# An eight-core decoder layer: squares of x into their own buffer and ahead of the evictions, and a first tile begun with 256 tokens

### What does this kernel compute?

```python
def _rms_norm(x, w):
    xf = x.astype(jnp.float32)
    r = lax.rsqrt(jnp.mean(xf * xf, axis=-1, keepdims=True) + EPS)
    return (xf * r).astype(x.dtype) * w.astype(x.dtype)

    xn = _rms_norm(h, norm_w)                    # h: tokens x 1024
    p = jnp.einsum('ntd,de->nte', xn, w_in)      # w_in: 1024 x 8704
    q, k, v, z_a, b, c, hc, z_b, g_a, g_b = jnp.split(p, _split_points(), axis=-1)
    ...
    u = jnp.where(valid[None, :, None], c * hc, 0)
    u_ext = jnp.concatenate([conv_prefix.astype(u.dtype), u], axis=1)
    o_b = b * _causal_conv(u_ext, conv_w)
    br_b = jnp.einsum('nte,ed->ntd', o_b * jax.nn.silu(z_b), w_proj_b)
```

### Which lines change?

The squares get two buffers of their own (xsq), and drop two of their waits; in ScalarE's order the square of unit i+2 now stands in front of the eviction of unit i, from i = 2 on. A new event "H" multiplies the first 256 tokens of the first 512-token item (item 1, chunk 0), for c ahead of the transposes of x 5, for h and z_b behind them; the groups of item 1 for these three then do only the other 256 tokens.

```diff
@@ -108,7 +108,12 @@
         conv(k, e)
         if (k, e) in after:
             x = after[k, e]
+            if x == 5:
+                add("H", 0)
             add("X", x)
+            if x == 5:
+                add("H", 1)
+                add("H", 2)
             if x == 3:
                 plan += [("W", ch) for ch in range(4, RING)]
             if x in (10, 14):
@@ -299,6 +304,7 @@
         xbuf = [sb("xbuf%d" % i, 80384 + 4096 * i, [128, D]) for i in range(4)]
         xnb = [sb("xnb%d" % i, 96768 + 2048 * i, [128, D], BF16) for i in range(2)]
         nwb = sb("nwb", 100864, [128, D])
+        xsq = [sb("xsq%d" % i, R2 + 29696 + 2048 * i, [128, D], BF16) for i in range(2)]
 
         cbuf = sb("cbuf", R1, [128, 520])
         ybuf = sb("ybuf", R1 + 2080, [128, 512])
@@ -509,6 +515,14 @@
                     for k in range(8):
                         ins = e.transpose(out=tp[:, k, :], in_=xnb[i % 2][:, k * 128:(k + 1) * 128], identity=ident[:])
                     ins.then_inc(s_xtr, 1)
+                elif ev[0] == "H":
+
+                    ty = ev[1]
+                    e.wait_ge(s_xev, 4)
+                    e.wait_ge((s_cev, s_u, s_g)[ty], 1)
+                    for kk in range(8):
+                        e.matmul(bank(conv_bank(1, ty))[:, 0:256], lhsT=ring[ty][:, kk, :], rhs=xnT[:, kk, 0:256],
+                                 start=(kk == 0), stop=(kk == 7))
                 elif ev[0] == "B" and ev[1] < NB:
                     _, k, ty = ev
                     j, t = ITEMS[k]
@@ -528,9 +542,10 @@
                     elif k > 0:
                         e.wait_ge((s_cev, s_u, s_g, s_y3)[ty], k)
                     width = wh if ty < 2 else w
-                    o = bank(conv_bank(k, ty))[:, 0:width]
+                    h0 = 256 if k == 1 and ty < 3 else 0
+                    o = bank(conv_bank(k, ty))[:, h0:width]
                     for kk in range(8):
-                        ins = e.matmul(o, lhsT=ring[ch % RING][:, kk, :], rhs=xnT[:, kk, c0:c0 + width],
+                        ins = e.matmul(o, lhsT=ring[ch % RING][:, kk, :], rhs=xnT[:, kk, c0 + h0:c0 + width],
                                        start=(kk == 0), stop=(kk == 7))
                     ins.then_inc(s_b[ty], 1)
                 elif ev[0] == "Q":
@@ -696,10 +711,8 @@
             def square_x(i):
                 e.wait_ge(d_x[i % 4], 16 * (i // 4 + 1))
                 if i >= 2:
-                    e.wait_ge(s_xtr, i - 1)
-                    e.wait_ge(s_xn, i - 1)
                     e.wait_ge(s_xrt, i - 1)
-                e.activation(out=xnb[i % 2][:], in_=xbuf[i % 4][:], func=AF.Square, scale=1.0 / 32,
+                e.activation(out=xsq[i % 2][:], in_=xbuf[i % 4][:], func=AF.Square, scale=1.0 / 32,
                              accum_out=ssx[i % 2][:]).then_inc(s_xsq, 1)
 
             e.preload_act_table_set("silu_and_others")
@@ -708,12 +721,13 @@
             for ev in plan:
                 if ev[0] == "X":
                     i = ev[1]
+                    if 2 <= i < NX - 2:
+                        square_x(i + 2)
                     e.wait_ge(s_xtr, i + 1)
                     e.copy(out=xnT[:, :, ucol(XU[i])], in_=bank_bf(XT_BANK[i % 2], 8)).then_inc(s_xev, 1)
                     if i == 1:
                         square_x(2)
-                    if 1 <= i < NX - 2:
-                        square_x(i + 2)
+                        square_x(3)
                 elif ev[0] == "B" and ev[1] < NB and ev[2] == 0:
                     k = ev[1]
                     j, t = ITEMS[k]
```

### Where does the old version spend its time?

One profiled execution on the slowest core, in us unless ns is written; L12 is line 12 of the kernel. 1 busy time (PEld: TensorE's weight loads), 2 busy tenths in 40 slices (PEclk: granted clock), 3 DMA queues, 4 the chain that ended last, 5 costly groups with the idle time before them and its releaser, 6 DMA issues.

```text
span 811.1 us, 15020 instructions; the slowest of 8 cores (803.4 to 811.1 us)
## 1 busy us (share of the span) xinstructions
PE 750.1 (92%) x4720; PEld 386.2 (48%) x4804; DVE 498.9 (62%) x823; ACT 313.4 (39%) x629; POOL 94.4 (12%) x193
## 2 busy tenths in 40 slices
PE   1789999999899998999999999997799999999998
PEld 1444454454444444456555566664344444444443
DVE  1466577889989999955887676677332233332433
ACT  3556454454444444445555455454111111111000
POOL 2212235010101001100000111111111111100000
PEclk9999999999999999999999999999899999999999
DMA  9847651192627525680323544455553339510983
GB/s 199 211 119 171 110 86 31 33 155 48 107 51 117 83 57 97 92 124 9 53 41 60 72 73 79 73 78 73 95 82 48 50 45 185 117 25 5 338 288 149
DMA packets 72622, 79.66 MB, mean 98 GB/s; under 512 B 47648, under 2 KB 48288, under 8 KB 71904
## 3 DMA queue, kind: packets, MB, share of 16 engines
q0 software_dynamic: 17968, 35.32, 28.8%
q1 hardware_dynamic: 54576, 43.37, 20.7%
HBM read 93.78 MB, written 13.51 MB: 132 GB/s over the span
## 4 chain that ended last, share of the span: by engine, by line
PE 74%; DVE 11%; issue 6%; ACT 4%; DMA 3%; DVEq 1%; POOL 0%; ACTq 0%; SPq 0%; POOLq 0%
PE p_pair L673 26%; PE p_pair L533 20%; PE p_pair L690 7%; PE p_pair L550 7%; PE p_pair L593 6%; PE p_pair L574 2%; DVE s_tCS L1088 2%; PE p_pair L634 2%; DMA s_oT<-s_onb 2%; PE p_pair L623 2%; DVE s_qb L1108 1%; DVE s_qr L1073 1%; DMA s_xbuf<-xin 1%; PE p_pair L510 1%; DVE s_xnb L852 1%
## 5 line engine op out<-in xcount | busy, mean ns | idle before, releaser
L533 PE MATMUL p_pair<-s_xnT,s_ring 128*128 128x512 bf16 (+2 forms) x1243 | 255.6, 356 | 15.0 <-DVE s_gbuf L905 4.2
L533 PEld LDWEIGHTS p_pair<-s_xnT,s_ring 128*128 128x128 bf16 x1280 | 118.1, 101 | 136.7 <-issue 25.1
L673 PE MATMUL p_pair<-s_xnT,s_ring 128*128 128x512 bf16 x494 | 118.1, 379 | 0.9
L550 PE MATMUL p_pair<-s_wqkv,s_xnT 128*128 128x512 bf16 x410 | 97.3, 380 | 0.3
L820 ACT ACTIVATE s_PT<-p_pair 128x1024 bf16<-128x1024 f32 x66 | 67.5, 1023 | 43.1 <-PE p_pair L574 41.6
L673 PEld LDWEIGHTS p_pair<-s_xnT,s_ring 128*128 128x128 bf16 x512 | 49.6, 98 | 56.7
L593 PE MATMUL p_pair<-s_xnT,s_wza 128*128 128x256 bf16 (+1 forms) x576 | 71.0, 269 | 2.0 <-DVE s_za L982 2.0
L1195 POOL DMA_DIRECT2D s_ring<-w_g x64 | 33.9, 538 | 333.6 <-PE p_pair L634 135.3
L673 PE MATMUL p_pair<-s_obT,s_ring 128*128 128x512 bf16 x245 | 61.3, 388 | 6.1 <-DVE s_sga L989 5.5
L996 DVE SCALAR_TENSOR_TENSOR s_sgb<-s_sgb,p_pair 128x512 f32<-128x512 f32 x32 | 21.9, 685 | 69.6 <-PE p_pair L673 69.6
L550 PEld LDWEIGHTS p_pair<-s_wqkv,s_xnT 128*128 128x128 bf16 x416 | 40.4, 98 | 47.5 <-issue 0.5
(11 more groups left out here) (110 smaller groups left out, 868.0 us busy)
## 6 DMA issues: line engine op xcount, KB each, us to landing
s_ring<-w_g POOLq DMA_DIRECT2D x64, 256.0 KB, 5.4
s_xbuf<-xin SPq DMA_DIRECT2D x18, 512.0 KB, 7.1
s_xo<-xin SPq DMA_DIRECT2D x17, 512.0 KB, 8.7
y<-s_xo SPq DMA_DIRECT2D x34, 256.0 KB, 5.2
s_ring<-w_b POOLq DMA_DIRECT2D x32, 256.0 KB, 6.1
s_wqkv<-w_qkv POOLq DMA_DIRECT2D x6, 512.0 KB, 9.5
s_wza<-w_za POOLq DMA_DIRECT2D x8, 256.0 KB, 7.2
s_wo<-w_o POOLq DMA_DIRECT2D x2, 1024.0 KB, 14.4
```

Source lines behind the costliest of these rows:

```text
L533: ins = e.matmul(o, lhsT=ring[ch % RING][:, kk, :], rhs=xnT[:, kk, c0:c0 + width], start=(kk == 0), stop=(kk == 7))
L550: ins = e.matmul(bank(Q_BANK[t % 4]), lhsT=xnT[:, k, ucol(u)], rhs=wqkv[w % 2][:, k, :], start=(k == 0), stop=(k == 7))
L673: ins = e.matmul(merge_bank(*ev), lhsT=ring[ch % RING][:, k, :], rhs=(xnT, qT, xnT, obT)[ty][:, k, c0:c0 + 512], start=(k == 0), stop=(k = ...
```

### How fast was the old version?

| | before |
|---|---|
| median of 3 runs (lowest to highest) | 811.46 us (810.63 to 812.77) |
| profiled execution: its time | 812.14 us |
| its span, slowest core (4) | 811.1 us |
| spans of the eight cores | 803.4 to 811.1 us |
| TensorE busy, share of the span | 750.1 us, 92% |
| VectorE busy | 498.9 us, 62% |
| ScalarE busy | 313.4 us, 39% |
| GpSimd busy | 94.4 us, 12% |

### What was expected?

TensorE was taken as the bound behind the early stretch. Savings of 3 to 3.5 us plus perhaps 0.5 us, less 0.8 us, left about 3 us: 808.4 us predicted, range 805.0 to 811.5 us.

### What happened to the run time?

The edit saved 0.77% of the run time.

| | before | after |
|---|---|---|
| median, both measured on the same chip (6 runs each) | 811.81 us | 805.51 us (804.98 to 806.48) |
| ratio of the times | 1 | 0.9923, 95% interval 0.9911 to 0.9935 |
| profiled execution: its time | 812.14 us | 805.17 us |
| its span, slowest core (4 in both) | 811.1 us | 804.0 us |
| spans of the eight cores | 803.4 to 811.1 us | 796.7 to 804.0 us |

The account below looks back on a forecast made before the run.

Parts of the forecast that it names:

- the first mechanism: TensorE, 17.0 to 32.8 us: half groups run in idle time; item 1's c, h, z_b 3 to 3.5 us sooner.
- the order of the squares: Square of x 5 and those the chain passes at 63.44 us come earlier: perhaps 0.5 us more saved.
- The fear of late loads: First 70 us: squares wait for loads before evictions, chunk 1's weights may come too late; 0.8 us taken off.
- The rival that the forecast named: A square waits several microseconds for a late load, holding back x 5's and later evictions; ends near 813.5 us; slower 0.08.
- It passes to the end: The remaining gain, about 3 us, should reach the kernel's end because TensorE is the bound behind the early stretch.

### Why the forecast of about 3 us faster came out at 6.3 us

**The direction and the first mechanism were right.** (Item 1 is the first item of 512 tokens, and its third group is z_b. A unit x is 128 rows: ScalarE squares it, VectorE scales it, TensorE turns it by transposes and ScalarE evicts the result; x 5 is the last of the four units that item 1 needs. The early half groups are the matmuls that the change moved ahead.) The forecast said that TensorE starves between 17 and 33 us, that 24 matmuls of 256 columns, in three half groups, would run in that idle time, and that item 1's first three groups would be done 3 to 3.5 us sooner. In the traces the third group was taken up 4.10 us sooner (38.67 to 34.57 us, mean of eight cores). Counted from the end of x 5's eviction, which sets aside when the loads landed, it took 7.36 us before and 3.20 us with the change, 4.2 us less. The forecast priced all three half groups at the slow pace, 1.7 us each and 5.1 us in all; on core 4 the first took 1.92 us and the other two 2.59 us together, since the pace rose in between. That made up for two things that the forecast left out: they start at 28.95 and not at about 28 us, behind the last group of item 0, and the transposes of x 5 stand between them (1.06 us); the last ends at 34.1 us, where 33 us were forecast. At 512 columns in 0.425 us (8 matmuls in 3.40 us) the first group used to run at the lower of two levels, 1.2 GHz, having come out of a wait of 1.76 us; the early half groups take over that slow stretch, and behind them the rest of the item runs at the higher level. The Trainium skill, page "TensorE: Matmul & The Clock Gate", section "What's actually happening", says that the unthrottled pace has to be released by activity; the trace agrees: the first eight 256-column matmuls take 1.92 us, and later groups of eight are taken up 0.87 us apart (35.95 and 36.82 us). When the early matmuls were kept but their work was done again in item 1, the way from the eviction to the third group took 5.91 us, against 7.65 us with no early matmuls: by the trace the pace brings 1.7 us of it and the moved work 2.7 us. The times don't split the two: that kernel took 0.9940 of the time before, between 0.9960 and 0.9923, and neither distance is clear of noise.

**The term that was mis-sized most is the order of the squares.** The forecast gave the earlier squares, that of x 5 and those that the chain passes at 63 us, perhaps 0.5 us. With the early matmuls kept and the squares put back behind the evictions, the kernel lost 3.1 us (0.9961 against 0.9923 of the time before): the order is about half of the gain. The traces show where: item 1's third group comes 0.76 us later behind the scaling of x 3, and TensorE's waits for scaled units between 33 and 100 us grow from 1.75 to 4.13 us. ScalarE works through its list in order; with the eviction first, root, scaling and transposes of a later unit stood 0.94 us behind, and TensorE waited 1.65 us for it instead of 0.74 us, at x 12 and again at x 16. (The Trainium skill, page "PSUM — Partial Sum Buffer", section "Engine vs sequencer instructions", says that ScalarE's queue is strictly first in, first out; the trace agrees, with the square starting at 60.49 us where the eviction before it began at 59.60 us and took 1.00 us.) Putting the order back only from x 8 on lost 3.5 us, only for x 4 to x 7 it lost 1.4 us, each to about 1.4 us: the squares of the later units, which the forecast rated at half a microsecond at most, carry most of it. That the time still fell inside the range, by half a microsecond, is owed to the width of the range and not to this term.

**The two parts add up; whether they also help each other is not shown.** The half groups alone brought 2.5 us, the squares alone 3.2 us, 5.7 us together, against 6.3 us for both; taken out of the change, the half groups cost 3.0 us and the order of the squares 3.1 us. Within the noise these are sums. The forecast added the parts up too. As a mark behind the stage take VectorE's ninth 512-token product of c and h: counted from the scaling of x 3 it came 2.14 us sooner with the half groups, 2.45 us with the squares and 5.55 us with both, 0.96 us more than the sum, with a scatter from core to core that makes about 0.6 us in that difference. What the traces do show is how the parts meet at x 5. With the squares alone it was scaled 1 us sooner behind x 3, and its eviction, now behind the square of x 7, ended 0.6 us sooner. With the half groups alone, the first of them pushed the transposes of x 5 back, and the eviction ended 0.3 us later. Together the earlier scaling pays for the first half group, the eviction ends where it did (9.57 and 9.59 us behind the scaling of x 3), and the other half groups cover the wait for it.

**The fear of late loads was right in kind and wrong in price.** The forecast took off 0.8 us in case the weights of chunk 1, the next 128 columns, come late. They do: TensorE waits 2.96 us for them (mean of eight cores), where it waited not at all before. But with the change that wait takes the place of another. The waits of TensorE between 34 and 60 us, first before, then after (engine, line, what it waited for, us in all, times, longest):

```profile
PE p_pair L510 <- DVE s_xnb L852: 1.8, 1, 1.8
```

```profile
PE p_pair L548 <- DMA s_ring<-w_b: 1.9, 2, 1.6
PE p_pair L516 <- DVE s_xnb L866: 0.2, 1, 0.2
```

The weights cost 1.9 us on this core, and the wait of 1.8 us for a scaled unit fell to 0.2 us. With only the half groups kept, TensorE waited as long for the weights (2.98 us) and 3.83 us for scaled units, where it waits 1.75 us with the change, so that 1.34 us of the 3.48 us that item 1 had won were given back by the ninth product. Whether asking for these weights sooner would win the 2.96 us was not tried. The rival that the forecast named, a square that holds back the eviction of x 5 for several microseconds because its load is late, did not occur. A square did wait for its load in front of an earlier eviction (1.24 us on core 4 at 23.40 us), and with the squares alone the square of x 7 held back the eviction of x 5 by 0.45 us on the slowest core, though not for a load.

**"It passes to the end" held.** VectorE's ninth product comes 5.46 us sooner (117.60 to 112.14 us, mean of eight cores), and through the next hundred microseconds TensorE is busy for over 95% of the time on every core, before and after. Over the whole span the eight cores end 6.4 us sooner on average (807.2 to 800.9 us). The last 0.9 us were not followed one by one. The lead does change in steps where the granted clock was down in one execution and not in the other, such as this one on core 4, before and then after (window, its length, busy time of PE, PEld, DVE, ACT and POOL, granted clock, DMA share, GB/s):

```profile
215.00:230.00 15.00, 12.38 (x67) 6.01 (x67) 13.23 (x24) 4.62 (x16) 0.41 (x1) 0.89 0.48 84
```

```profile
210.00:225.00 15.00, 12.34 (x75) 6.27 (x75) 13.82 (x25) 4.97 (x18) 0.53 (x1) 1.00 0.38 76
```

The lead of this core grows from 4.71 to 5.53 us there. Whether the change makes such drops rarer was not tested.

The main cause, then: idle time of TensorE in the first 88 us was filled by early half groups (the way from x 5's eviction to item 1's third group fell from 7.36 to 3.20 us) and shortened by squares ahead of evictions (the waits for scaled units fell from 5.17 to 1.75 us), less a new wait of 2.96 us for weights. The half groups and the order are worth about 3 us each, of 6.3 us.

### What carries over to other kernels?

On an engine that works in order, put the instruction that starts a chain to the bottleneck ahead of the one that nobody waits for yet; the buffers that removed a false dependence brought nothing measurable here until the order used them. Where a stage starves, look for part of the next work whose inputs are already there, but check what it delays (here the transposes of x 5) and what it now wants too soon (here the weights of chunk 1). Where two such parts meet at one wait, as here at the eviction of x 5, take each of them out by itself to see what it is worth.

### What did the runs show of the hardware that was not expected?

As the forecast had noted, the granted clock of core 4 reads 1.00 between 32.8 and 36.2 us before, while eight 512-column matmuls take 3.40 us there and 1.73 us at 50 us: the slow pace at the start is not in that column, and has to be read from the length of the matmuls. On core 0 the column does show it (0.50 from 27 to 33 us), and item 1 takes as long there (7.58 us from the eviction of x 5 to its third group, 7.51 us on core 4). Between 41 and 51 us the column falls on every core before: core 4 has 0.66 over 45 to 50 us, behind a wait of 1.8 us for a scaled unit, and each core loses 1.7 us of clock time there; with the change two of the eight cores lose none.

The loads of weights take about twice as long at the start as later. Over the whole kernel a 256 KB load takes 5.4 to 6.1 us from issue to landing in the median; in the first 75 us of core 4 it takes 11.3 us before and 10.7 us with the change (queue, number of loads, size, median us to landing, before and then after):

```profile
s_ring<-w_b POOLq DMA_DIRECT2D x8, 256.0 KB, 11.3
```

```profile
s_ring<-w_b POOLq DMA_DIRECT2D x8, 256.0 KB, 10.7
```

So the load of 12.66 us that the chain now begins with is not a slower one: the longest of these eight took 12.9 us before and 13.5 us with the change. The weights are wanted sooner. The page's shares show that only as a rise of DMA in the chain from 3% to 5%.
